# Prefix sums of the gates' logarithms: from matmuls on TensorE to a scan on VectorE

**Profile.** The page is one execution under the profiler, slowest core; times in us unless marked ns, Lnnn a source line. Parts: engine busy times, 40 slices in busy tenths (PEclk is TensorE's granted clock), DMA queues, the critical chain, the costliest instruction groups (busy, mean ns, idle before and its releaser), DMA issues. The chain is left out here.

```text
span 4452.6 us, 74044 instructions; the slowest of 8 cores (4413.6 to 4452.6 us)
## 1 busy us (share of the span) xinstructions
PE 4043.3 (91%) x24753; PEld 2222.0 (50%) x24753; DVE 1775.6 (40%) x3320; ACT 1876.5 (42%) x2751; POOL 991.8 (22%) x1087
## 2 busy tenths in 40 slices
PE   5999899999899998998999999959998899999994
PEld 2444443344444444544433344538567576586672
DVE  4666666642332213666666632342112111121134
ACT  3587788842331213677788832321111111111112
POOL 0132333333200000122333333241111111111201
PEclk8999999999999999999999999979999999999997
DMA  5000121132474341001121032527887777888887
GB/s 131 1 14 16 34 51 32 31 66 40 101 180 95 86 90 52 1 14 25 30 47 38 26 64 40 128 49 137 147 151 146 140 140 141 147 155 156 165 183 226
DMA packets 116476, 390.97 MB, mean 88 GB/s; under 512 B 19184, under 2 KB 30960, under 8 KB 97904
## 3 DMA queue, kind: packets, MB, share of 16 engines
q0 software_dynamic: 65008, 275.09, 34.8%
q1 hardware_dynamic: 51072, 110.65, 7.7%
HBM read 576.98 MB, written 49.61 MB: 141 GB/s over the span
## 5 line engine op out<-in xcount | busy, mean ns | idle before, releaser
L979 ACT ACTIVATE PT<-ps 128x1024 bf16<-128x1024 f32 x1024 | 1022.9, 1034 | 281.9 <-PE ps L767 281.7
L2191 PE MATMUL ps<-xgT,wgu_t 128*128 128x256 bf16 (+1 forms) x7168 | 850.1, 283 | 86.9 <-issue 59.3
L2191 PEld LDWEIGHTS ps<-xgT,wgu_t 128*128 128x128 bf16 x7168 | 709.2, 99 | 228.9 <-issue 93.2
L2262 ACT ACTIVATE sge<-ps 128x304 f32<-128x304 f32 x448 | 166.8, 421 | 751.8 <-PE ps L2191 710.6
L2213 PE MATMUL ps<-wdn_t,aT 128*128 128x512 bf16 x2016 | 443.4, 379 | 3.4 <-DVE yst L2303 3.4
L2327 DVE TENSOR_TENSOR aT<-ps,sge 128x304 bf16<-128x304 f32 x448 | 191.9, 469 | 631.8 <-PE ps L2191 611.0
L1553 PE MATMUL ps<-hT,wm_t 128*128 128x512 bf16 x1536 | 362.9, 379 | 0.0
L2213 PEld LDWEIGHTS ps<-wdn_t,aT 128*128 128x128 bf16 x2016 | 195.3, 98 | 233.0 <-issue 7.1
L1745 PE MATMUL ps<-hT,wf_t 128*128 128x512 bf16 x1408 | 304.7, 379 | 0.0
L1580 ACT ACTIVATE sg<-ps,vec 128x512 bf16<-128x512 f32 x192 | 131.7, 687 | 353.7 <-PE ps L1553 352.9
L1553 PEld LDWEIGHTS ps<-hT,wm_t 128*128 128x128 bf16 x1536 | 150.3, 98 | 181.3 <-issue 0.2
(11 more groups left out here) (296 smaller groups left out, 6395.5 us busy)
## 6 DMA issues: line engine op xcount, KB each, us to landing
wgu_t<-wE POOLq DMA_DIRECT2D x112, 1024.0 KB
wdn_t<-wEd POOLq DMA_DIRECT2D x112, 512.0 KB
wf_t<-wF POOLq DMA_DIRECT2D x22, 1024.0 KB, 9.0
ropeAt<-ropeA SPq DMA_DIRECT2D x40, 512.0 KB, 4.1
wm_t<-wM POOLq DMA_DIRECT2D x48, 384.0 KB, 4.8
xrb<-x SPq DMA_DIRECT2D x19, 512.0 KB, 5.7
xra<-x SPq DMA_DIRECT2D x16, 512.0 KB, 9.7
x<-xrb SPq DMA_DIRECT2D x16, 512.0 KB, 6.4
```

The lines of the kernel that those rows point to most:

```text
L979: e.activation(out=t.PT[sl % 3][:], in_=src, func=AF.Exp, scale=scale).then_inc(s.ex.h, 1)
L2191: ins = e.matmul(ps[banks[2 * v + i]][:, 0:b - a], wv[:, v, c, k, :], t.xgT[:, k, a:b], start=(k == 0), stop=(k == 7))
L2262: e.activation(out=t.sge[n % 3][:, 0:HALF], in_=ps[GU_BANKS[ch % 2][i]][:, 0:HALF], func=AF.Silu).then_inc(s.es.h, 1)
```

**Timings so far.**

| | before |
|---|---|
| median time | 4450.23 us |
| profiled execution | 4454.21 us, span 4452.6 us |
| granted clock, 8 cores | 0.967 to 0.971 |
| TensorE busy | 4043.3 us (91%) |
| ScalarE busy | 1876.5 us (42%) |
| VectorE busy | 1775.6 us (40%) |
| GpSimd busy | 991.8 us (22%) |

**Reference program.**

```python
la_f = heads(jax.nn.log_sigmoid((c_af @ w_c_af_up + b_c_af).astype(f32)) / C_TAU, C_HEADS)
la_b = heads(jax.nn.log_sigmoid((c_ab @ w_c_ab_up + b_c_ab).astype(f32)) / C_TAU, C_HEADS)
oc = bidir_gla(qc, kc, vc, la_f, la_b)
...
    b = jnp.cumsum(log_a.reshape(shp + (dk,)), axis=3)  # inclusive cumulative log decay in chunk
    q_t = q * jnp.exp(b)
    k_t = k * jnp.exp(-b)
    scores = jnp.where(causal, jnp.einsum('bhncd,bhnsd->bhncs', q_t, k_t), 0.0)
    intra = jnp.einsum('bhncs,bhnsv->bhncv', scores, v)
    b_last = b[:, :, :, -1:, :]
    chunk_kv = jnp.einsum('bhncd,bhncv->bhndv', k * jnp.exp(b_last - b), v)
    chunk_decay = jnp.exp(b_last[:, :, :, 0, :])
```

**Change tried.** The gates' matmul now gives its result with the channels on the partitions and 512 tokens as columns. ScalarE writes exponential and logarithm into a tile of four times 129 columns whose first column of each is zero. VectorE forms the running sums with one scan over the 516 columns, in which a column of zeros in the multiplier starts each tile anew, and subtracts each tile's value at column 64. The exponentials read this tile. The two memsets of the middle column go, and the table of masks with them. The parts of a step stand in other slots.

```diff
@@ tiles
+    t.sp = at("sp", [128, 4, 129], F32, 127424)
+    t.cs = at("cs", [128, 4, 129], F32, 17024)
+    t.ends1 = at("ends1", [128, 4, 129], BF16, 19104)
+    t.eb = at("eb", [128, 4, 129], F32, 129504)
+    t.eg = at("eg", [128, 4, 129], F32, 131584)
@@ slot_table
-        put(w + 6, "gsc", n)
-        put(w + 7, "gsc_e", n)
+        put(w + 2, "gsc", n)
+        put(w + 3, "gsc_e", n)
...
-            put(c, "gsp", n + 1)
-            put(c + 1, "gsp_x", n + 1)
-            put(c + 2, "gsp_l", n + 1)
-            put(c + 3, "gcu", n + 1)
-            put(c + 4, "gcu_q", n + 1)
-            put(c + 5, "gcu_d", n + 1)
-            put(c + 5, "gcu_k", n + 1)
-            put(c + 6, "gcu_t", n + 1)
+            put(w + 4, "gsp", n + 1)
+            put(w + 5, "gsp_x", n + 1)
+            put(w + 6, "gsp_l", n + 1)
+            put(w + 7, "gcu", n + 1)
+            put(w + 8, "gcu_c", n + 1)
+            put(w + 9, "gcu_q", n + 1)
+            put(w + 10, "gcu_d", n + 1)
+            put(w + 10, "gcu_k", n + 1)
+            put(w + 11, "gcu_t", n + 1)
...
-            project(w + 2, ("q", 2 * n + 2, 0, True), 5)
-            project(w + 4, ("q", 2 * n + 3, 0, True), 5)
+            project(w + 6, ("q", 2 * n + 2, 0, True), 5)
+            project(w + 8, ("q", 2 * n + 3, 0, True), 5)
         elif n < 31:
-            project(w + 2, ("n2a", n - 11, 0, True), 5)
-            project(w + 4, ("n2b", n - 11, 0, True), 5)
+            project(w + 6, ("n2a", n - 11, 0, True), 5)
+            project(w + 8, ("n2b", n - 11, 0, True), 5)
...
+    rank = {"gcu_c": -1, "got": 0, "gst": 3, "rec": 2, "ev": 2}
...
+def columns(n):
+
+    return (slice(0, 128), 0, 128) if step_of(n)[1] else (slice(1, 129), 128, 0)
@@ mixers_pe
-            for q in range(4):
-                ins = e.matmul(ps[5][:, TT(q)], t.cT[:, TT(gi * 4 + q)], t.wup[:, d, :], start=True, stop=True)
-            ins.then_inc(s.gpe.h, 1)
+            e.matmul(ps[5][:], t.wup[:, d, :], t.cT[:, TB(gi)], start=True, stop=True).then_inc(s.gpe.h, 1)
             free[5] = (s.gac.h, s.gac.at(4 * n + SE, l))
-        elif kind == "gcu":
-            n = a[0]
-            d = step_of(n)[1]
-            take(5)
-            e.wait_ge(s.gac.h, s.gac.at(4 * n + SL, l))
-            for q in range(4):
-                ins = e.matmul(ps[5][:, TT(q)], t.sp[:, TT(q)], t.cst[:, 3 + d, :], start=True, stop=True)
-            ins.then_inc(s.gpe.h, 1)
-            free[5] = (s.gac.h, s.gac.at(4 * n + EK, l))
@@ mixers_act
-            e.activation(out=t.sp[:], in_=ps[5][:], func=AF.Exp, scale=-1.0).then_inc(s.gac.h, 1)
+            e.wait_ge(s.gpe.h, s.gpe.at(3 * n + SP, l))
+            if n:
+                e.wait_ge(s.gac.h, s.gac.at(4 * (n - 1) + EK, l))
+            e.activation(out=t.sp[:, :, 1:129], in_=ps[5].rearrange("p (j c) -> p j c", j=4), func=AF.Exp, scale=-1.0).then_inc(s.gac.h, 1)
         elif kind == "gsp_l":
             n = a[0]
             e.wait_ge(s.gac.h, s.gac.at(4 * n + SE, l))
-            e.activation(out=t.sp[:], in_=t.sp[:], func=AF.Ln, bias=ones, scale=1.0).then_inc(s.gac.h, 1)
+            e.activation(out=t.sp[:, :, 1:129], in_=t.sp[:, :, 1:129], func=AF.Ln, bias=ones, scale=1.0).then_inc(s.gac.h, 1)
         elif kind == "gcu_q":
             n = a[0]
-            e.wait_ge(s.gpe.h, s.gpe.at(4 * n + CU, l))
-            if n:
-                e.wait_ge(s.gdv.h, s.gdv.at(8 * (n - 1) + QT, l))
-            e.activation(out=t.eb[:], in_=ps[5][:], func=AF.Exp, scale=-1.0 / 16, bias=t.lnsc[:, 0:1]).then_inc(s.gac.h, 1)
+            own = columns(n)[0]
+            e.wait_ge(s.gdv.h, s.gdv.at(8 * n + CX, l))
+            e.activation(out=t.eb[:, :, own], in_=t.sp[:, :, own], func=AF.Exp, scale=-1.0 / 16, bias=t.lnsc[:, 0:1]).then_inc(s.gac.h, 1)
         elif kind == "gcu_k":
             n = a[0]
             if n:
                 e.wait_ge(s.gpo.h, s.gpo.at(n - 1, l))
-            e.activation(out=t.eg[:], in_=ps[5][:], func=AF.Exp, scale=1.0 / 16).then_inc(s.gac.h, 1)
+                e.wait_ge(s.gdv.h, s.gdv.at(8 * (n - 1) + DD, l))
+            e.activation(out=t.eg[:], in_=t.sp[:], func=AF.Exp, scale=1.0 / 16).then_inc(s.gac.h, 1)
@@ mixers_dve
+        elif kind == "gcu":
+            n = a[0]
+            e.wait_ge(s.gac.h, s.gac.at(4 * n + SL, l))
+            if n:
+                e.wait_ge(s.gdv.h, s.gdv.at(8 * (n - 1) + CX, l))
+            else:
+                e.wait_ge(s.gct.h, s.gct.at(0, l))
+            flat = [x[:].rearrange("p j c -> p (j c)") for x in (t.cs, t.sp, t.ends1)]
+            e.tensor_tensor_scan(flat[0], flat[1], flat[2], 0.0, ALU.add, ALU.mult).then_inc(s.gdv.h, 1)
+        elif kind == "gcu_c":
+            n = a[0]
+            d = step_of(n)[1]
+            e.wait_ge(s.gdv.h, s.gdv.at(8 * n + CS, l))
+            x = [t.cs[:], t.cs[:, :, 64:65].to_broadcast([128, 4, 129])]
+            e.tensor_tensor(out=t.sp[:], in0=x[d], in1=x[1 - d], op=ALU.subtract).then_inc(s.gdv.h, 1)
         elif kind == "gcu_d":
             n = a[0]
             h, d, gi = step_of(n)
-            mid, end, other = ((63, 127, 0), (64, 0, 2))[d]
-            tiles = t.eb[:].rearrange("p (j c) -> p j c", j=4)
+            own, end = columns(n)[:2]
             e.wait_ge(s.gac.h, s.gac.at(4 * n + EQ, l))
             if n >= 2:
                 e.wait_ge(s.gss.h, s.gss.at(4 * (n - 1) - 1, l))
 
-            e.tensor_copy(out=t.ends[:, d, 4 * gi + 1:4 * gi + 5], in_=tiles[:, :, end]).then_inc(s.gdv.h, 1)
-            e.wait_ge(s.gdv.h, s.gdv.at(8 * n + DC, l))
-            e.scalar_tensor_tensor(out=t.dec[:, d, 4 * gi:4 * gi + 4], in0=t.ends[:, d, 4 * gi + other:4 * gi + other + 4], scalar=128.0, in1=tiles[:, :, mid],
-                                   op0=ALU.mult, op1=ALU.mult).then_inc(s.gdv.h, 1)
-            e.wait_ge(s.gdv.h, s.gdv.at(8 * n + DD, l))
-            e.memset(tiles[:, :, mid:mid + 1], float(128.0 ** -0.5)).then_inc(s.gdv.h, 1)
-            e.wait_ge(s.gdv.h, s.gdv.at(8 * n + MQ, l))
+            e.tensor_copy(out=t.ends[:, d, 4 * gi + 1:4 * gi + 5], in_=t.eb[:, :, end]).then_inc(s.gdv.h, 1)
             e.wait_ge(s.gqk.h, s.gqk.at(h * 8 + gi * 2, l))
             if n >= 2:
                 e.wait_ge(s.gout.h, s.gout.at(n - 2, l))
-            e.tensor_tensor(out=t.qt[n % 2][:], in0=t.qTc[:, TB(gi)], in1=t.eb[:], op=ALU.mult).then_inc(s.gdv.h, 1)
+            out, x = [z.rearrange("p (j c) -> p j c", j=4) for z in (t.qt[n % 2][:], t.qTc[:, TB(gi)])]
+            e.tensor_tensor(out=out, in0=x, in1=t.eb[:, :, own], op=ALU.mult).then_inc(s.gdv.h, 1)
         elif kind == "gcu_t":
             n = a[0]
-            mid = (63, 64)[step_of(n)[1]]
+            h, d, gi = step_of(n)
+            start = columns(n)[2]
+            other = (0, 2)[d]
+
             e.wait_ge(s.gac.h, s.gac.at(4 * n + EK, l))
-            e.memset(t.eg[:].rearrange("p (j c) -> p j c", j=4)[:, :, mid:mid + 1], 1.0).then_inc(s.gdv.h, 1)
+            e.wait_ge(s.gdv.h, s.gdv.at(8 * n + DC, l))
+            e.scalar_tensor_tensor(out=t.dec[:, d, 4 * gi:4 * gi + 4], in0=t.ends[:, d, 4 * gi + other:4 * gi + other + 4], scalar=float(128.0 ** 0.5),
+                                   in1=t.eg[:, :, start], op0=ALU.mult, op1=ALU.mult).then_inc(s.gdv.h, 1)
@@ mixers_pool
-            e.wait_ge(s.gdv.h, s.gdv.at(8 * n + MK, l))
+            e.wait_ge(s.gac.h, s.gac.at(4 * n + EK, l))
             if n:
-                e.wait_ge(s.gpe.h, s.gpe.at(4 * (n - 1) + SC, l))
+                e.wait_ge(s.gpe.h, s.gpe.at(3 * (n - 1) + SC, l))
             alone()
-            done(e.tensor_tensor(out=t.kt[:], in0=t.kTc[:, TB(gi)], in1=t.eg[:], op=ALU.mult), s.gpo, n)
+            out, x = [z.rearrange("p (j c) -> p j c", j=4) for z in (t.kt[:], t.kTc[:, TB(gi)])]
+            done(e.tensor_tensor(out=out, in0=x, in1=t.eg[:, :, columns(n)[0]], op=ALU.mult), s.gpo, n)
```

More of the change, by code:

```diff
@@ L85, in consts_pack @@
     s = np.arange(128)
[L87 to L90, removed]
+    c["trif"] = (s[:, None] <= s[None, :]).astype(np.float32)
+    c["trib"] = (s[:, None] >= s[None, :]).astype(np.float32)
     c["sut"] = (s[:, None] < s[None, :]).astype(np.float32)
@@ L102, in pack_inputs @@
     out["cst"] = cst
-    r = np.arange(128)
-    out["msk"] = np.ascontiguousarray(np.stack([r[:, None] <= r[None, :], r[:, None] >= r[None, :]], 1).astype(np.float32))
     cosA, sinA, tabB = rope_tables()
@@ L215, in TT @@
     return slice(tt * 128, (tt + 1) * 128)
-SP, CU, TR, SC = 0, 1, 2, 3
+SP, TR, SC = 0, 1, 2
 SE, SL, EQ, EK = 0, 1, 2, 3
-DC, DD, MQ, QT, MK, KC, M1, M2 = range(8)
+CS, CX, DC, QT, DD, KC, M1, M2 = range(8)
 def make_sems(K, es, nc):
@@ L251, in make_sems @@
     s.gcp, s.gct, s.gpj, s.gqk, s.gv = ev("gcp", 4), ev("gct", 5), ev("gpj", 48), ev("gqk", 32), ev("gv", 16)
-    s.gpe, s.gac, s.gdv, s.gpo = ev("gpe", 128), ev("gac", 128), ev("gdv", 256), ev("gpo", 32)
+    s.gpe, s.gac, s.gdv, s.gpo = ev("gpe", 96), ev("gac", 128), ev("gdv", 256), ev("gpo", 32)
```

(57 more changed lines are left out.)

**Outcome.** Change in run time: +1.6%.

The change made the kernel slower: ratio to before 1.0157, with a 95% interval of 1.0121 to 1.0193, or about 4518 us against 4448. The forecast was 4395 us. (Executions in which one die ran slower, at a lower granted clock, are left out of every ratio and time here; of the changed kernel two are left, 4510.9 and 4523.3 us.)

The account below looks back on a forecast made before the run. TensorE and ScalarE were taken to bound the mixer in turns, VectorE not; 4450 - 70 (gates' parts) + 15 (VectorE's delay of the eviction) = 4395 us, range 4360 to 4440.

Parts of the forecast that it names:

- the gain on the gates' own parts: Mixer, second half of each step: TensorE 1.1 us and ScalarE 1.2 us shorter, 1.1 us a step on the bound, 70 us.
- 15 us for VectorE's added work: Mixer: scan and subtraction delay the eviction freeing the attention's accumulator; 1.8 us more VectorE work a step, 15 us taken back.
- room on ScalarE in the first half of a step: Mixer: TensorE sets the pace there, so the gates' exponential (0.59 us) and logarithm (0.73 us) fit on ScalarE.
- a scan at the reciprocal's rate of 3.7 us: Ahead of the accumulator's eviction: TensorE waits some 2.5 us more a step, 160 against 70 gained, 4540 us; over 2% slower 0.07.

**Why the prediction was wrong.**

**What decided.** A layer's mixer is walked through in 512 slots, one attention exponential each, and 16 slots make a step. The change also moved the rotation of the second attention's queries, from slot 4 to slot 8 of each step: the diff moves it together with the gates' parts, which use the same PSUM bank 5. The forecast was a sum of two terms, the gain on the gates' own parts and 15 us for VectorE's added work; what else moved stood in it at nothing, without a reason, and this is the step that failed. The rotated query goes through VectorE, GpSimd, VectorE again and a copy by DMA to the next step's first score matmul. With that chain late, TensorE stands idle there at the end of each of 32 steps (15 to 30 of 0 to 31, in both layers). When each pair of blocks read the queries of the pair before, and nothing else was changed, the kernel went from 4517 us, 1.0157 of the time before, to 4451 us, 0.9977 of it; the second halves of the two mixers went from 410.7 and 409.1 to 376.7 and 377.5 us, 66 us together. This is the main cause.

**It takes enough lateness and a short tail together.** With the queries' last product alone put from slot 8 to slot 12 in the kernel before, the ratio was 0.9986: no loss. There the copy was issued 6.96 us after slot 8's exponential and the next step began at 10.54. The copy lands about 2 us after its issue, so in time. In the changed kernel it was issued at 8.48 us, and without the wait (each pair reading the queries before) the next step began at 10.00. The shorter slots 12 and 13 took slack from a chain that does not get shorter with them.

**The slots made it late, and the scan only a little.** With scan and subtraction cut to a quarter and the queries late, 1.2 of the 1.55 us by which the next step's start was held stayed, and the kernel took about 4442 us; the same with the queries of the pair before took about 4414 us.

**The wait costs more than itself.** The longest such wait on core 3, 4.10 us, is followed by matmuls of 0.6 us where 0.38 is usual: TensorE did nothing from 575 to 578 us, and in the next 3 us the granted clock was 0.61 in the mean, so mostly at its 1.2 GHz level (2.4 is the other). Timeline, and busy times with the granted clock after GpSimd's column, changed kernel, core 3:

```profile
579.07 0.58 PE L771 MATMUL ps<-qa,kA 64*128 64x512 bf16 x1 [4.10 <-DMA qs<-qa]
...
579.61 0.61 PE L792 MATMUL ps<-PT,Va 128*128 128x512 bf16 x1
```

```profile
575.00:578.00 3.00, 0.00 (x0) 0.00 (x0) 0.63 (x2) 0.67 (x1) 1.90 (x3) 1.00 0.84 181
578.00:581.00 3.00, 1.93 (x7) 0.78 (x8) 0.00 (x0) 1.02 (x1) 0.00 (x0) 0.61 1.09 282
```

Over 546 to 922 us on core 4, about the second half of the first mixer, the mean clock was 1.00 before, 0.96 after, and 0.99 when each pair read the queries of the pair before. In this order:

```profile
546.00:922.00 376.00, 349.79 (x2108) 148.15 (x2106) 241.68 (x464) 317.28 (x392) 123.40 (x121) 1.00 0.15 35
```

```profile
546.00:922.00 376.00, 321.66 (x1803) 124.78 (x1803) 254.12 (x426) 291.04 (x355) 124.11 (x107) 0.96 0.15 36
```

```profile
546.00:922.00 376.00, 339.21 (x1947) 131.95 (x1945) 277.54 (x466) 319.76 (x392) 138.45 (x120) 0.99 0.15 35
```

**Right: 1.1 us a step off the slots of the prefix matmuls, 70 us in all.** It came where it was forecast: slots 12 and 13 together went from 3.2 to 3.4 us a step to 2.0 to 2.3. ScalarE now sets the pace there: in the changed kernel it runs five attention exponentials in a row without a gap (core 3).

```profile
600.37 4.67 ACT L973 ACTIVATE PT<-ps 128x1024 bf16<-128x1024 f32 x5
```

**Only partly right: room on ScalarE in the first half of a step.** The forecast put the gates' exponential and logarithm there as costing nothing. They now stand in slots 5 and 6, and the two ScalarE passes of the moved rotation (`rsb`) in slots 7 and 8, where they stood in 3 and 4. In steps 16 to 31 ScalarE has almost no gap left, slots 6 to 9 of one step (core 4):

```profile
618.52 0.71 ACT L997 ACTIVATE sp<-sp,ones 128x512 f32<-128x512 f32 x1
619.33 1.02 ACT L973 ACTIVATE PT<-ps 128x1024 bf16<-128x1024 f32 x1
620.25 0.68 ACT L983 ACTIVATE rsb<-ps,epsb 128x512 f32<-128x512 f32 x1
621.27 1.02 ACT L973 ACTIVATE PT<-ps 128x1024 bf16<-128x1024 f32 x1 [0.34 <-PE ps L772]
622.19 0.62 ACT L987 ACTIVATE rsb<-rsb 128x512 f32<-128x512 f32 x1
622.71 1.01 ACT L973 ACTIVATE PT<-ps 128x1024 bf16<-128x1024 f32 x1
623.77 0.72 ACT L1002 ACTIVATE eb<-sp,lnsc 128x512 f32<-128x512 f32 x1
```

Before, the exponentials of slots 6 and 7 waited for their score matmuls:

```profile
609.48 1.02 ACT L979 ACTIVATE PT<-ps 128x1024 bf16<-128x1024 f32 x1 [0.91 <-PE ps L767]
611.21 1.02 ACT L979 ACTIVATE PT<-ps 128x1024 bf16<-128x1024 f32 x1 [0.70 <-PE ps L767]
```

Slots 7 and 8 together went from 2.73 to 3.33 us in these 32 steps, and stayed so when each pair read the queries of the pair before; ScalarE was busy for 2.21 us of them before (core 4) and for 3.24 after. That is 19 us, read from the traces; no run took it apart.

**Mis-sized: the 15 us taken back for VectorE.** Its cost was about 52 us: that much the mixers gained when three quarters of scan and subtraction were left out, with each pair reading the queries of the pair before; the whole of them costs no less. The scan was sized well, 1.25 us as its median (1.40 in the mean) against 1.2 forecast. The subtraction was taken at 0.7 us and took 1.51 us whenever a GpSimd product was still running when it began, and both stand right ahead of the accumulator's eviction. TensorE's wait for that eviction in one mixer went from 23.5 to 36.8 us, and to 15.6 us with the small scan. The 1.51 us are a wait for GpSimd. Changed kernel, core 3:

```profile
668.34 2.21 DVE L1201 TENSOR_TENSOR_SCAN cs<-sp,ends 128x516 f32<-128x516 f32 x1 [0.36 <-ACT sp L997]
669.60 2.01 POOL L1373 TENSOR_TENSOR y0T<-nd,den 64x512 bf16<-64x512 f32 x1
670.65 1.51 DVE L1207 TENSOR_TENSOR sp<-cs 128x516 f32<-128x516 f32 x1
...
675.81 1.14 POOL L1388 TENSOR_TENSOR kt<-kTc,eg 128x512 bf16<-128x512 bf16 x1
676.09 1.40 DVE L1168 TENSOR_TENSOR qa<-t,rsb 128x512 bf16<-128x512 f32 x1
```

In all 294 slow subtractions of the eight cores the GpSimd product (1.26 us where nothing holds it) began during the scan, ended 1.06 us after the scan, and the subtraction ended 0.55 us after that product. The queries' product likewise ended 0.55 us after the GpSimd instruction beside which it began, with 0.60 to 1.10 us of that one left, and so took 1.14 to 1.64 us. The Trainium skill (SBUF — State Buffer, section on the two separate sides) says that a VectorE instruction with two SBUF inputs and a GpSimd instruction that reads SBUF share a port pair, and that of the two the one that comes second "fully blocks" until the first is done. The trace agrees, in both directions: the scan holds GpSimd's product, and that product holds the subtraction.

**The alternative that was named, a scan at the reciprocal's rate of 3.7 us, did not occur.** The way in which the kernel did get slower was not on the list.

**The sum, in the mixers.** -70 us (slots 12 and 13) + 66 us (late queries) + 52 us (VectorE) = +48 us; the mixers together got 63 us longer. The remaining 15 us no run took apart; the 19 us of slots 7 and 8, less small shifts elsewhere, would fill them. With scan and subtraction in place of the matmuls but nearly everything in the slots of before, the ratio was 1.0005: there the two gate exponentials fell into one slot of ScalarE, and TensorE's freed 1.1 us became a wait for ScalarE.

**What to carry to other kernels.**

When a schedule is rearranged, list everything that moves, not only what the change is about, and for each piece the first instruction that needs its result and the slack between. A chain that ends in a DMA keeps its length when the compute around it shrinks: here 2 us of copy, after a product that had come to start 6 us later in the step, cost 2 us in each of 32 steps, against a gain of 1.1 us in each of 64. Room on an engine is used up by everything that moves there, so it is counted slot by slot. An operation that is off the bound on average still costs where it stands directly ahead of the eviction that TensorE waits for.

**What the runs showed of the hardware.**

- A scan over 516 float32 columns takes 1.22 us on VectorE with GpSimd idle (1.25 in the median of all), a little under twice a plain pass (0.70 us), and far under the reciprocal (0.93 us for 128 columns).
- The subtraction of 516 columns and the product of 512 take 0.70 and 0.68 us alone. Where a GpSimd instruction runs when they begin they end 0.55 us after it, at 1.51 and up to 1.64 us; the scan ends 1.09 us after it, at up to 2.21 us. Where GpSimd's instruction begins second, the product keeps its 0.68 us (64 of 64 times). A GpSimd product of 1.26 us that began during a scan took 2.0 to 2.3 us.
- A copy between partition halves of 128x512 bf16, issued on SyncE's queue, lands 1.9 to 2.0 us after its issue (median), and up to 5.3 us where the DMA engines are busy (share 0.84 and more, 181 to 282 GB/s). The Trainium skill (DMA: Bandwidth & Descriptors, on the anatomy of one DMA) puts the fixed cost of a DMA issued by GpSimd at about 2.0 us; the copies here, on the other queue, come to the same.
- After a TensorE wait of 4.1 us the granted clock fell to its lower level for the next matmuls (0.58 and 0.61 us where 0.38 is usual); this comes on top of the wait.
